# Block one's output projection in three parts of K

**Trace summary.** One profiled execution on the slowest core, in us unless ns is written; L12 is line 12 of the kernel. 1 busy time (PEld: TensorE's weight loads), 2 busy tenths in 40 slices (PEclk: granted clock), 3 DMA queues, 4 the chain that ended last, 5 costly groups with the idle time before them and its releaser, 6 DMA issues.

```text
span 3800.2 us, 51348 instructions
## 1 busy us (share of the span) xinstructions
PE 3479.6 (92%) x21663; PEld 2366.9 (62%) x21663; DVE 1467.8 (39%) x2520; ACT 568.7 (15%) x1089; POOL 487.0 (13%) x440
## 2 busy tenths in 40 slices
PE   8999999998899887777777759999999999999999
PEld 5887777775545432323232328754588888888888
DVE  4567677787212200000000114573133364454442
ACT  2223222222202100000000013101100010331000
POOL 1410110000000000000000000032000000465511
PEclk9999999998999899999999989999999999999999
DMA  4312111113051899999999986335333322223432
GB/s 117 82 53 57 53 53 50 53 51 126 23 192 63 330 421 421 422 422 422 420 421 419 419 320 161 95 95 123 96 111 109 111 69 89 78 89 109 154 107 75
DMA packets 321260, 672.81 MB, mean 177 GB/s; under 512 B 43228, under 2 KB 227974, under 8 KB 267685
## 3 DMA queue, kind: packets, MB, share of 16 engines
q1 hardware_dynamic: 312293, 639.50, 46.4%
q0 software_dynamic: 8768, 30.42, 2.2%
HBM read 639.58 MB, written 47.05 MB: 181 GB/s over the span
## 4 chain that ended last, share of the span: by engine, by line
PE 41%; SPq 22%; issue 1%; DMA 1%; DVE 1%; ACT 0%; POOLq 0%; POOL 0%; DVEq 0%; ACTq 0%
SPq L2127 22%; PE stream_bank L2716 20%; PE stream_bank L2621 7%; PE stream_bank L3373 5%; PE stream_bank L2619 2%; PE experts_run_bank L2173 1%; PE stream_bank L3174 1%; DMA whole_big<-in_expert_w_down 1%; PE stream_bank L3261 1%; PE stream_bank L3237 1%; PE experts_run_bank L2193 0%; PE stream_bank L2505 0%; PE stream_bank L3248 0%; ACT whole_big L2487 0%; PE stream_bank L3226 0%
## 5 line engine op out<-in xcount | busy, mean ns | idle before, releaser
L2716 PE MATMUL stream_bank<-whole_big 128*128 128x256 f32 x3584 | 783.5, 380 | 0.6 <-DVE whole_big L3840 0.6
L2716 PEld LDWEIGHTS stream_bank<-whole_big 128*128 128x128 f32 x3584 | 679.3, 190 | 97.4 <-issue 3.7
L2173 PE MATMUL experts_run_bank<-whole_big 128*64 128x512 f32 x2048 | 488.7, 624 | 170.9 <-DMA whole_big<-in_expert_w_gate 100.9
L310 PE MATMUL first_bank<-whole_big 128*128 128x256 f32 x2240 | 539.9, 390 | 0.0
L2173 PEld LDWEIGHTS experts_run_bank<-whole_big 128*64 128x64 f32 x2048 | 170.3, 143 | 487.9 <-issue 487.8
L310 PEld LDWEIGHTS first_bank<-whole_big 128*128 128x128 f32 x2240 | 415.5, 192 | 90.9 <-issue 30.1
L2767 DVE TENSOR_TENSOR whole_big<-stream_bank,whole_big 128x256 f32<-128x256 f32 x292 | 119.5, 422 | 428.7 <-PE stream_bank L2716 428.6
L2621 PE MATMUL stream_bank<-whole_big 128*128 128x512 f32 x640 | 278.8, 594 | 0.0
L2193 PE MATMUL experts_run_bank<-whole_big 128*64 128x512 f32 x1024 | 230.0, 596 | 35.5 <-DMA whole_big<-in_expert_w_down 23.0
L2238 DVE TENSOR_TENSOR whole_big<-whole_big,experts_run_bank 128x512 f32<-128x512 f32 x16 | 11.0, 687 | 642.6 <-PE experts_run_bank L2173 642.6
L2621 PEld LDWEIGHTS stream_bank<-whole_big 128*128 128x128 f32 x640 | 120.2, 190 | 145.5 <-issue 145.0
(11 more groups left out here) (481 smaller groups left out, 3677.6 us busy)
## 6 DMA issues: line engine op xcount, KB each, us to landing
whole_big<-in_expert_w_gate SPq DMA_DIRECT2D x128, 1024.0 KB, 27.5
whole_big<-in_expert_w_up SPq DMA_DIRECT2D x128, 1024.0 KB, 29.3
whole_big<-in_expert_w_down SPq DMA_DIRECT2D x128, 1024.0 KB, 26.6
whole_big<-in_w_in SPq DMA_DIRECT2D x110, 1024.0 KB, 5.8
whole_big<-in_w_out SPq DMA_DIRECT2D x16, 1024.0 KB, 7.5
whole_big<-in_w_out SPq DMA_DIRECT2D x8, 2048.0 KB, 12.7
gates_two<-whole_big SPq DMA_DIRECT2D x40, 256.0 KB, 8.0
whole_big<-gates_two POOLq DMA_DIRECT2D x40, 256.0 KB, 3.0
```

Of the source, the lines that this page charges most:

```text
L310: mm = pe.matmul(self.place(m), weights[:, k, :], left[:, k, :], start=(k == 0), stop=(k == 7))
L2173: mm = pe.matmul(bank[self.half(h), :], self.x_T[:, PARTS * q + k, self.half(h)], self.ring[slot][:, k, :], start=(q == 0 and k == 0), sto ...
L2716: mm = pe.matmul(self.place[m % 3], weights[:, k, :], left[:, k, :], start=(k == 0), stop=(k == self.k - 1))
```

**Old kernel.**

| what | value |
|---|---|
| median of the runs | 3800.16 us |
| profiled execution: time, span | 3801.9 us, 3800.2 us |
| PE busy | 3479.6 us (92%) |
| DVE busy | 1467.8 us (39%) |
| ACT busy | 568.7 us (15%) |
| chain that ended last | PE 41%, SPq 22%, DVE 1% |
| mean granted clock of TensorE | 0.974 |

**Computes.**

```python
def first_block(x, ...):
    u = rms_norm(h, norm_mix[l])
    proj = u @ w_in[l]
    ...
    y_conv = conformer_conv(conv_val, conv_gate, ...)   # 31 taps, layer norm over 1024 channels, silu
    y_rwkv = rwkv7_time_mix(rwkv_cols, ...)             # recurrence over 16 heads of 64
    mixed = jnp.concatenate([y_conv, y_rwkv], axis=-1)  # [512, 2048]
    h = h + mixed @ w_out[l]                            # w_out [2048, 2048]
    v = rms_norm(h, norm_ffn[l])
    h = h + hierarchical_moe(v, ...)                    # top 2 of 32 experts
```

**Change tried.** Four K tiles of `y` (8 to 11) are multiplied first, in 16 "early" units of four steps: twelve units in slots `L4` to `Y` of pair 6, one between the two column sums of pair 7, three after them. The convolution's half of K follows as before. `Middle` keeps K tiles 12 to 15, four steps a unit. Each early unit has its own addition to `rows`, so `rows` is loaded earlier, in four panels. The weights of the third part take half the room, so that expert chunks 8 to 11 are loaded before the token tiles. The convolution's taps on VectorE are spread otherwise in pair 6.

```diff
+EARLY_TILES = 4
+CLOSINGS = [("early", i, EARLY_TILES) for i in range(12)] + [("sum", 0, 8), ("early", 12, EARLY_TILES), ("var", 0, 8)]
+CLOSINGS += [("early", i, EARLY_TILES) for i in range(13, 16)] + [("out", i, 8) for i in range(16)]
-CLOSE_SHARE = (8, 0, 0, 4, 4, 0, 0, 0, 0, 4, 4, 4, 4, 4, 4, 4, 4, 4, 4, 4, 4, 4, 8)
+EARLY_SHARE = (0,) * 11 + (4,) * 12
+CLOSE_SHARE = (8, 2, 2, 4, 4, 3, 3, 3, 3) + (4,) * 13 + (8,)
-CONV_LAST = (0, 3, 0, 2, 2, 2, 2, 3, 2, 0, 0, 2, 2, 6, 4, 6, 1, 1, 1, 1, 2, 2, 4)
+CONV_LAST = (0, 3, 0, 2, 2, 2, 2, 3, 2, 0, 0, 2, 2, 4, 3, 3, 2, 2, 2, 2, 3, 3, 4)
...
+    def early_step(self, pe, mixed_T, i, k):
+        u = EARLY_U[i]
+        panel, token = divmod(i, 4)
+        slot, h = panel // 2, panel % 2
+        wide = self.ring[slot][:, :, :].rearrange("p (k two) c -> p k (two c)", two=2)
+        if k == 0:
+            if i < 2:
+                self.read(pe, 7 * GROUPS_ONE - 2 + i)
+            self.open(pe, u)
+            if token == 0:
+                pe.wait_ge(self.arrived[slot][h], 16 * ((GROUPS_ONE, 1)[slot] + 1))
+        bank = self.bank[u % 2]
+        mm = pe.matmul(bank[:, :], mixed_T[:, CT + k, token * P:(token + 1) * P], wide[:, 4 * h + k, :],
+                       start=(k == 0), stop=(k == EARLY_TILES - 1))
+        if k == EARLY_TILES - 1:
+            mm.then_inc(self.product, 1)
...
-                sp.dma_start(rows[:, :, :], a["x"][0].rearrange("(t p) d -> p t d", p=P)).then_inc(sem["rows_in"], 16)
+                for panel in range(4):
+                    cut = slice(panel * T, (panel + 1) * T)
+                    sp.dma_start(rows[:, :, cut], a["x"][0].rearrange("(t p) d -> p t d", p=P)[:, :, cut]).then_inc(rows_in[panel], 16)
+                    if panel == 0:
+                        dense.load_early(sp, 2)
+                        dense.load_early(sp, 3)
...
+                def add_early(i):
+                    u = EARLY_U[i]
+                    bank = dense.done(dve, u)
+                    if i % 4 == 0:
+                        dve.wait_ge(rows_in[i // 4], 16)
+                    at = rows[:, i % 4, (i // 4) * T:(i // 4 + 1) * T]
+                    tt(at, at, bank[:, :], ALU.add).then_inc(dense.bank_free[u % 2], 1)
...
     def sync_late(self, sp, i):
-        view = self.a["w_out"][0][1024:2048, T * i:T * i + T].rearrange("(k p) c -> p k c", p=P)
-        for h in range(2):
-            sp.dma_start(self.late[i][:, 4 * h:4 * h + 4, :], view[:, 4 * h:4 * h + 4, :]).then_inc(self.late_in[i], 16)
+        view = self.a["w_out"][0][1024 + EARLY_TILES * P:2048, T * i:T * i + T].rearrange("(k p) c -> p k c", p=P)
+        sp.dma_start(self.late[i][:, :, :], view).then_inc(self.late_in[i], 16)
...
-        sp.wait_ge(dense.product, OUT_U + 12)
-        self.sync_late(sp, 2)
-        sp.wait_ge(dense.product, OUT_U + 16)
-        self.sync_late(sp, 3)
+        for i in range(2):
+            sp.wait_ge(dense.product, OUT_U + 12 + 4 * i)
+            for c in (8 + 2 * i, 9 + 2 * i):
+                self.expert.load(sp, c % 2, c, c, None)
...
-            for k in range(8):
-                mm = pe.matmul(bank[:, :], self.mixed_T[:, 8 + k, t * P:(t + 1) * P], self.late[cb][:, k, :], start=(k == 0), stop=(k == 7))
+            late = 8 - EARLY_TILES
+            for k in range(late):
+                mm = pe.matmul(bank[:, :], self.mixed_T[:, CT + EARLY_TILES + k, t * P:(t + 1) * P], self.late[cb][:, k, :],
+                               start=(k == 0), stop=(k == late - 1))
```

More of the change, by code:

```diff
@@ L1 @@
+import itertools
 import math
@@ L138 @@
 GROUPS_ONE, FIRST_GROUPS = (len(UNITS_ONE) - N_IN) // 2, 5
-SUM_U, VAR_U, OUT_U = N_IN, N_IN + 1, N_IN + 2
+EARLY_TILES = 4
+CLOSINGS = [("early", i, EARLY_TILES) for i in range(12)] + [("sum", 0, 8), ("early", 12, EARLY_TILES), ("var", 0, 8)]
+CLOSINGS += [("early", i, EARLY_TILES) for i in range(13, 16)] + [("out", i, 8) for i in range(16)]
+CLOSE_END = list(itertools.accumulate(steps for _, _, steps in CLOSINGS))
+SUM_U, VAR_U, OUT_U = (N_IN + [kind for kind, _, _ in CLOSINGS].index(kind) for kind in ("sum", "var", "out"))
+EARLY_U = [N_IN + p for p, (kind, _, _) in enumerate(CLOSINGS) if kind == "early"]
 SHIFTED = [u for u, (kind, _) in enumerate(UNITS_ONE) if kind in ("lora", "rank", "r", "k", "v")]
@@ L174, in group_of, with closing_share, closed_in @@
     return (UNITS_ONE.index((kind, j)) - N_IN) // 2
-def out_finished(slot):
-    done = sum(CLOSE_SHARE[:slot]) - 2 * CT
-    return range(max(done, 0) // 8, max(done + CLOSE_SHARE[slot], 0) // 8)
+def closing_share(j):
+    return EARLY_SHARE if j == CT - 2 else CLOSE_SHARE if j == CT - 1 else (0,) * len(SLOTS_ONE)
+def closed_in(j, slot):
+    before = sum(sum(closing_share(i)) for i in range(j)) + sum(closing_share(j)[:slot])
+    return [p for p, end in enumerate(CLOSE_END) if before < end <= before + closing_share(j)[slot]]
 CONV_CENTRES = {"A1": range(0, 4), "A2": range(4, 8)}
@@ L254, in out_use, with load_early @@
     def out_use(self, panel):
-        return (GROUPS_ONE, 1)[panel % 2] + panel // 2 + 1
+        return (GROUPS_ONE + 1, 2)[panel % 2] + panel // 2 + 1
+    def load_early(self, sp, panel):
+        slot, h = panel // 2, panel % 2
+        if slot == 0:
+            sp.wait_ge(self.made, 7 * (GROUPS_ONE - 1) + 5)
+            sp.wait_ge(self.summed, 4 * GROUPS_ONE)
+        else:
+            sp.wait_ge(self.made, 7 * GROUPS_ONE)
+            sp.wait_ge(self.taken, 7 * GROUPS_ONE)
+        wide = self.ring[slot][:, :, :].rearrange("p (k two) c -> p k (two c)", two=2)
+        view = self.w_out[1024:1024 + EARLY_TILES * P, T * panel:T * panel + T].rearrange("(k p) c -> p k c", p=P)
+        sp.dma_start(wide[:, 4 * h:4 * h + 4, :], view).then_inc(self.arrived[slot][h], 16)
     def load_out(self, sp, panel):
@@ L263, in load_out @@
         else:
[L264 to L267, removed]
+            sp.wait_ge(self.product, EARLY_U[8 * panel + 7] + 1)
         view = self.w_out[0:1024, T * panel:T * panel + T].rearrange("(k p) c -> p k c", p=P)
@@ L634, in stream_one @@
         conv_var, conv_rstd = rate, change
-        out_left = OUT_U + (sum(CLOSE_SHARE) - 2 * CT) // 8
+        closed_units = sum(end <= sum(EARLY_SHARE) + sum(CLOSE_SHARE) for end in CLOSE_END)
+        out_left = N_IN + closed_units
         bank = s.banks()
@@ L644, in stream_one @@
         quarters = tmp
-        names = ["quarters_kept", "sig_made", "held_conv", "held_y", "back_conv", "back_y", "settled", "counted", "masks", "cleared", "rows_in", "mixed", "ranks",
+        names = ["quarters_kept", "sig_made", "held_conv", "held_y", "back_conv", "back_y", "back_y_late", "settled", "counted", "masks", "cleared", "mixed", "ranks",
                  "lora_w", "lora_a", "lora_g", "key_sum", "bonus_sum", "sig", "gate_ev", "keys", "keys_sq", "keys_root", "logs", "exps",
@@ L652, in stream_one @@
         sem = {n: s.sem(n) for n in names}
+        rows_in = [s.sem(f"rows_in{panel}") for panel in range(4)]
         middle = Middle(s, a, dense, sem["pair_done"], sem["c_scaled"], R, big, rows, mixed_T, gain, gates, ident, ones,
@@ L718, in _ @@
                 sp.dma_start(mixed_T[:, 0:4, :], held_conv[0:4].rearrange("i p t -> p i t")).then_inc(sem["back_conv"], 16)
-                dense.load_out(sp, 0)
+                dense.load_early(sp, 0)
+                sp.wait_ge(dense.made, last + 6)
+                sp.wait_ge(sem["held_y"], 64)
+                sp.dma_start(mixed_T[:, CT:CT + 4, :], held_y[0:4].rearrange("i p t -> p i t")).then_inc(sem["back_y"], 16)
+                dense.load_early(sp, 1)
+                sp.wait_ge(dense.made, last + 7)
+                for panel in range(4):
[4 more added lines that the diff above has]
+                        dense.load_early(sp, 3)
                 sp.wait_ge(sem["held_conv"], 16 * CONV_HELD)
                 sp.dma_start(mixed_T[:, 4:CONV_HELD, :], held_conv[4:CONV_HELD].rearrange("i p t -> p i t")).then_inc(sem["back_conv"], 16)
-                dense.load_out(sp, 1)
-                sp.wait_ge(sem["held_y"], 64)
-                sp.dma_start(mixed_T[:, CT:CT + 4, :], held_y[0:4].rearrange("i p t -> p i t")).then_inc(sem["back_y"], 16)
-                sp.dma_start(rows[:, :, :], a["x"][0].rearrange("(t p) d -> p t d", p=P)).then_inc(sem["rows_in"], 16)
                 sp.wait_ge(sem["conv"], 32 * (CONV_HELD + 1))
                 sp.wait_ge(sem["held_y"], 16 * Y_HELD)
-                sp.dma_start(mixed_T[:, CT + 4:CT + Y_HELD, :], held_y[4:Y_HELD].rearrange("i p t -> p i t")).then_inc(sem["back_y"], 16)
+                sp.dma_start(mixed_T[:, CT + 4:CT + Y_HELD, :], held_y[4:Y_HELD].rearrange("i p t -> p i t")).then_inc(sem["back_y_late"], 16)
+                dense.load_out(sp, 0)
+                dense.load_out(sp, 1)
                 dense.load_out(sp, 2)
@@ L731, in _ @@
                 sp.wait_ge(sem["y_mm"], CT)
-                middle.sync_late(sp, 0)
-                middle.sync_late(sp, 1)
+                for i in range(4):
```

(65 more changed lines are left out.)

**Estimate beforehand.** TensorE was taken to set the end around the change. Waits and clock win 33 us, additions cost 2.8: the projection starts some 26 us later, the stage after is 56.7 us shorter, net 30 us: 3770 us, range 3760 to 3784.

**Effect.** Change in run time: -0.72%.

The changed kernel takes 3773.82 us (median of 4 runs, 3769.73 to 3775.55) against 3798.97 us for the kernel before on the same chip: 25 us faster. The ratio over the runs is 0.9928, 95% interval 0.9916 to 0.9939; the two medians alone give 0.9934, which lies in the interval. How the runs are compared can so make some 2 us of difference. The profiled execution has a span of 3773.8 us (3800.2 before), a mean granted clock of 0.981 (0.974) and PE busy for 3470.4 us (3479.6).

The account below looks back on a forecast made before the run.

Parts of the forecast that it names:

- 22.1 us of waits: TensorE's waits in pairs six and seven that the new steps stand in front of: 8.7 + 3.7, 7.1 and 2.6 us.
- The waits for the state updates and for the last silu: Pairs six and seven: waits of 8.7 + 3.7 us for the state updates, 2.6 us for the last silu, to be filled.
- The 7.1 us for a level's eviction: TensorE's wait for a level's eviction, 7.1 us, counted among the waits the new steps would fill.
- The 3.6 us wait: TensorE's wait before the last level, forecast to stay because no step is put there.
- some 7.7 us: Gaps brought the clock to 0.50; 5.44 and 9.94 us of work ran at half speed, so full TensorE wins this.
- about 3 us more in neighbouring stretches: Further clock gain of about 3 us expected in stretches beside the two slices that ran at half speed.
- 56.7 us: Time of 64 steps, half of the second half of K, moved from the token-tile stage between steps of pairs six and seven.
- About four additions: Of sixteen more VectorE additions of 0.69 us, twelve hide; about four lie in the chain opening the projection, 2.8 us.
- The stage behind: The token-tile stage after the projection was to be 56.7 us shorter, its units shrinking from 8.2 to about 4.65 us.
- selection and scaling: Token-tile stage: VectorE's selection, about 4 us a token tile, and ScalarE's scaling, 2.0 us, still fit the shorter units.
- The expert chunks for the freed slots: Their loads into freed ring slots start earlier, into a full ring, and gain nothing more.
- The rival: VectorE keeps pair six's pace, steps paid in full in both pairs, additions 11 us on top: 3811 us; slower given 0.03.

**Why the prediction was right, and which of its terms were mis-sized.**

The prediction was 3770 us, 30 us faster, and 3773.8 us was measured, inside the range of 3760 to 3784. Its main mechanism held: the main cause of the gain is that 64 matmul steps left the token-tile stage, where TensorE never rests, and were put in front of waits in pairs 6 and 7, which swallowed more than half of them. They gave back 55.0 us there and cost 29.6 us here. With pair 6 left without its twelve early units (16 units of four of these steps there are), so that twelve units stood in slots of pair 7 where TensorE does not wait, and everything else kept, the kernel took 3796.7 us: 22.9 us slower than the changed kernel, and only 4.0 us faster than the kernel before. With only the four units of pair 7 moved behind its waits it took 3777.9 us. So the waits of pair 6, with the clock that went with them, carry most of the gain.

- The new steps were to fill 22.1 us of waits. Measured 20.1 us of idle time less. The waits for the state updates and for the last silu went fully, and so did three of 0.7 to 1.1 us that the sum had left out, 2.6 us. The 7.1 us for a level's eviction went too, but TensorE now waited 3.7 us in its place for the PSUM bank of an early unit, and 1.3 us for the bank that the column sum and the column variance came to share. The 3.6 us wait that was forecast to stay stayed.
- By the clock a full TensorE was to win some 7.7 us, and about 3 us more in neighbouring stretches. Too small: the same work took 12.6 us less in the two pairs (granted clock 0.61 and 0.84 before, 0.97 after), all but an estimated 0.7 us of it by the clock, and 1.4 us less at the start of the projection, 14.0 us. The error was to read the clock in two slices where the timeline held the whole stretch. The level of 0.50 also slowed the column sum (14 of its 16 instructions took 8.39 us, and 6.28 us after); no idle time stands near them. By the Trainium skill, TensorE: Matmul & The Clock Gate, the table at its head, the clock is "up to 2.4 GHz"; the two levels that the rows here show, 0.50 and 1.00, are 1.2 and 2.4 GHz.
- The 64 steps were counted at 56.7 us in their new place too. This is the largest term that missed. In pieces between recurrence steps they took 62.3 us: a piece of four steps takes 3.6 us, 0.91 us a step against 0.89 us in the long stream, a piece of one step 1.05 us, the first unit ran at a lowered clock, 5.3 us for four steps.
- About four additions were to lie in the chain (variance, root, reciprocal, scaling, silu) that opens the projection, 2.8 us. This step was wrong, and that 2.8 us came out all the same is luck. The chain from the column variance to the first scalings did become 2.8 us longer, but no addition stands in it. TensorE runs in order, and early steps ahead of the scores made VectorE idle for 3.50 us in place of 0.68 before the masks, with a 3.3 us reciprocal and all scalings behind them. Moving these steps behind the scores brought the idle time back to 0.68 us with the additions left alone. The Trainium skill, TensorE: Matmul & The Clock Gate, Step-by-step: what each phase is for, has it that "the MATMULs themselves stay in program order". The trace agrees for steps and scores: three steps from 987.91 us, scores only from 992.48 us. It differs by up to 0.17 us between small matmuls: in the kernel before, the first 64x64 matmul of one group starts at 907.30 us and the last of the group ahead of it in the program at 907.47 us. Where additions do cost is the bank: the level's eviction that TensorE would have waited for started on VectorE at 1002.45 us, the addition that it did wait for at 1003.65 us, 1.2 us later.
- The stage behind was to be 56.7 us shorter. Measured 55.0 us; the units shrank from 8.2 to 4.8 us, and selection and scaling did fit.
- The expert chunks for the freed slots were to gain nothing more. Right against the kernel before, but incomplete. Had they stayed in the last token tile, which is now half as long, the gain would have shrunk: with them there the kernel took 3780.9 us, as the store of the last normalised rows landed after 13.5 us in place of 3.8, and the first gather after 6.6 us in place of 4.9. The early loads bring nothing, they keep what the rest brought.

The sum of the measured terms: 62.3 - 20.1 - 12.6 = 29.6 us paid in the two pairs, less 1.4, 55.0 and 0.6 us, makes 27.4 us; the pairs began 1.0 us later in this profiled execution, which gives its 26.4 us. The forecast was 56.7 - 33 + 2.8 - 56.7, about -30 us. In the measured sum a longer chain shows as idle time that is left, so the forecast's 22.1 - 2.8 = 19.3 us stands against 20.1. The steps cost 5.6 us more and the stage behind gave 1.7 us less; 3.3 us more from the clock, 0.8 us more of idle time and the 0.6 us at the end made up for part of it. The rival, that VectorE keeps pair 6's pace and all steps are paid in full (3811 us), did not come: VectorE was busy for 40.5 of 61.1 us there, and TensorE without a pause.

How the 20.1 us of idle time and the 14.0 us of clock would share the gain if one came without the other was not tried; no run held the clock down with the waits filled. Nor did a run move the additions of the early units ahead of VectorE's scalings.

**What to carry to other kernels.**

Work without a dependence is worth moving out of a stage that TensorE fills entirely into one where it waits, even if it must be cut along K and added to the result in more passes; count as gain the idle time and also the time that the slowed clock takes from the work between and behind the waits, over the whole stretch. Put the filling in front of the wait and behind whatever another engine's chain needs next. Look also at where the other engine takes the filling's result out of its bank: one that stands behind a long group holds up the next filling, here for 3.7 us. When a stage gets shorter, look at what its loads shared it with: a store or gather on the chain that comes behind megabytes of weights lands later, here by 9.7 and 4.3 us.

**What the runs showed of the hardware.**

- The same instructions ahead of the change took a varying time: the last key sum of pair 6 stood at 885.7, 888.9, 891.4, 891.5, 891.6, 892.4 and 892.4 us in seven profiled executions of seven kernels. So spans of single executions can't be compared to better than some microseconds, while stretches between equal instructions can (the part from the experts' first matmul to the end was 2534.1 to 2537.4 us in the same seven).
- A gather issued by GpSimd was slowed from 4.9 to 9.2 us by loads that SyncE had issued. The Trainium skill, DMA: Bandwidth & Descriptors, Issuing engines are not separate DMA queues, says that such transfers run on the same 16 engines and interleave. The trace agrees in that the gather is slowed: 9.2 us behind five loads of 1 MB, 4.9 us behind one.
- TensorE's clock stayed at 0.50 after the waits were over: in the kernel before it was busy for 9.94 of 10 us from 930 to 940 us and still at 0.50; from 940 to 950 us the granted clock was 0.92.
